# MLP up stage of a decoder layer: two of seven products accumulate in another's bank, the operands' sums move from GpSimd to VectorE, two norms are placed later

### Which function is being tuned?

```python
h = rms_norm(x, norm_mlp_pre[l])
m = jnp.square(jax.nn.relu(h @ w_up[l])) @ w_down[l]
x = x + rms_norm(m, norm_mlp_post[l])
```

### What was edited?

P2 is accumulated in P1's bank: ScalarE still copies P1 out (P6 needs it), and then takes ReLU from the bank that holds P1 + P2, in place of VectorE's addition. P4 is accumulated in P7's bank, so that VectorE's second addition after P7 goes. t3, t4 and their rests are made by VectorE, not GpSimd, in an order given by tables, and the last two norms stand inside the loop over products.

```diff
+SECOND_SUM, SECOND_REST = (0, 1, 5, 6), (2, 3, 4, 7, 8)
+SECOND_DVE = {2: [(0, 0), (0, 1)], 3: [(0, 2), (0, 3)], 4: [(1, 0), (1, 1), (0, 5)], 5: [(1, 2), (0, 6), (0, 4)],
...
+              14: [(2, 7)], 15: [(3, 7)], 16: [(1, 8)], 17: [(2, 8), (3, 8)]}
+SECOND_ACT = {3: [(0, 0), (0, 1)], 4: [(0, 2)], 5: [(1, 0), (1, 1)], 6: [(1, 2), (0, 3)], 7: [(2, 0), (2, 1)], 8: [(2, 2), (0, 4)],
+              9: [(3, 0), (3, 1)], 10: [(3, 2), (1, 3)], 11: [(1, 4), (2, 3)], 12: [(2, 4), (3, 3)], 13: [(3, 4)]}
-SECOND_LAG = 2
+UP_NORM = {0: 6, 3: 7}
-UP_BANK = [(0, 3, 1, 2)[n % 4] if n < 2 * NP else n % 8 for n in range(len(UP))]
+OWN_BANK = [n for n, (_, p) in enumerate(UP) if n >= 2 * NP and p not in ("P2", "P4")]
+UP_BANK = [((0, 3), (1, 2))[n // 4 % 2][n % 2] if n < 2 * NP else
+           OWN_BANK.index(UP_AT[(b, {"P2": "P1", "P4": "P7"}.get(p, p))]) % 8 for n, (b, p) in enumerate(UP)]
# GpSimd: t3, t4 and their rests leave
-            def second_half_sum(j, part):
-            def second_half_rest(j, part):
...
# ScalarE: ReLU straight from the bank of P1 + P2
                 if p == "P2":
-                    relu_square(n, u11_s[block_slot(b)], u11_made)
+                    u = u11_s[block_slot(b)]
+                    act.wait_ge(up_done, n + 1)
...
+                    after(s.activation(u[:], ps[:, UP_BANK[n], :], ACT.Relu))
+                    s.activation(u[:], u[:], ACT.Square).then_inc(u11_made, 1)
# VectorE
+                elif part == 5:
+                    dve.wait_ge(tq_sum, SUM_AT[(j, 1)])
+                    v.tensor_tensor(t3_sum[:, :, cols], t2_sum[:, :, cols], raw_t1[:, 0:4, cols], ALU.subtract).then_inc(tq_sum, 1)
...
-            mlp_norm(6)
-            mlp_norm(7)
...
-                if p == "P1":
+                if p in ("P1", "P2"):
                     return
...
-                    v.tensor_tensor(u11_s[m][:], o, p1_s[m][:], ALU.add).then_inc(up_evac, 1)
...
-                    v.tensor_tensor(u22[:], o, c[:], ALU.add)
-                    v.tensor_tensor(a[:], o, a[:], ALU.add).then_inc(up_evac, 1)
+                    v.tensor_tensor(u22[:], o, c[:], ALU.add).then_inc(up_evac, 1)
...
             for n in range(len(UP)):
                 b, p = UP[n]
+                for x in SECOND_DVE.get(n, []):
+                    second_half(*x)
                 if n + LEAD < len(UP):
                     quad_lo(n + LEAD)
+                if n in UP_NORM:
+                    mlp_norm(UP_NORM[n])
# TensorE
                 if same and UP[same[-1]][1] == "P1":
                     pe.wait_ge(p1_done, UP[same[-1]][0] + 1)
+                elif same and UP[same[-1]][1] == "P2":
+                    pe.wait_ge(u11_made, UP[same[-1]][0] + 1)
                 elif same:
                     pe.wait_ge(up_evac, UP_EVAC[same[-1]])
...
-                                k == 0, k == 3)
+                                k == 0 and p not in ("P2", "P4"), k == 3, p in ("P2", "P4"))
```

More of the change, by code:

```diff
@@ L140 @@
 UP_LAST = {UP_AT[(b, "P4")]: b for b in range(NB)}
-SECOND_HALF = ([(0, 0), (0, 1), (0, 2), (0, 3)] + [x for j in range(1, 4) for x in ((j, 0), (j, 1), (j - 1, 4), (j, 2), (j, 3))]
-               + [(3, 4)])
+SECOND_SUM, SECOND_REST = (0, 1, 5, 6), (2, 3, 4, 7, 8)
+SECOND_DVE = {2: [(0, 0), (0, 1)], 3: [(0, 2), (0, 3)], 4: [(1, 0), (1, 1), (0, 5)], 5: [(1, 2), (0, 6), (0, 4)],
[3 rows of a table added]
+SECOND_ACT = {3: [(0, 0), (0, 1)], 4: [(0, 2)], 5: [(1, 0), (1, 1)], 6: [(1, 2), (0, 3)], 7: [(2, 0), (2, 1)], 8: [(2, 2), (0, 4)],
+              9: [(3, 0), (3, 1)], 10: [(3, 2), (1, 3)], 11: [(1, 4), (2, 3)], 12: [(2, 4), (3, 3)], 13: [(3, 4)]}
+_dve = [x for n in sorted(SECOND_DVE) for x in SECOND_DVE[n]]
+SUM_AT = {x: n + 1 for n, x in enumerate(x for x in _dve if x[1] in SECOND_SUM)}
+REST_AT = {x: n + 1 for n, x in enumerate(x for x in _dve if x[1] in SECOND_REST)}
+HIGH_AT = {x: n + 1 for n, x in enumerate(x for n in sorted(SECOND_ACT) for x in SECOND_ACT[n])}
 UP_TR = {1: 4, 3: 5, 5: 6, 7: 7}
-SECOND_LAG = 2
+UP_NORM = {0: 6, 3: 7}
 UP_MOVING = {"P1": "b11", "P2": "b21", "P3": "b22", "P4": "t4", "P5": "t1", "P6": "t2", "P7": "t3"}
@@ L155 @@
 ENDING = 4
-UP_BANK = [(0, 3, 1, 2)[n % 4] if n < 2 * NP else n % 8 for n in range(len(UP))]
-UP_EVAC = [sum(p != "P1" for _, p in UP[:n + 1]) for n in range(len(UP))]
+OWN_BANK = [n for n, (_, p) in enumerate(UP) if n >= 2 * NP and p not in ("P2", "P4")]
+UP_BANK = [((0, 3), (1, 2))[n // 4 % 2][n % 2] if n < 2 * NP else
+           OWN_BANK.index(UP_AT[(b, {"P2": "P1", "P4": "P7"}.get(p, p))]) % 8 for n, (b, p) in enumerate(UP)]
+UP_EVAC = [sum(p not in ("P1", "P2") for _, p in UP[:n + 1]) for n in range(len(UP))]
 U_MADE = {"a22": 1, "a21": 2, "a12": 3}
@@ L452, in build @@
         hn_ready, hn_tr, hn_raw, hn_hi, hn_lo = (sem(n) for n in ("hn_ready", "hn_tr", "hn_raw", "hn_hi", "hn_lo"))
-        tq_sum, tq_sum_p, tq_hi, tq_lo, tq_lo_p = (sem(n) for n in ("tq_sum", "tq_sum_p", "tq_hi", "tq_lo", "tq_lo_p"))
+        tq_sum, tq_hi, tq_lo = sem("tq_sum"), sem("tq_hi"), sem("tq_lo")
         half_loaded = [sem(f"half_loaded{n}") for n in range(4)]
@@ L800, in _ @@
             for what in POWS:
[L801 to L806, removed]
                 if what == ("down", 4):
@@ L1215, in second_half_hi @@
                         act.wait_ge(sq_done, SQ[("mlp", NT - 1)] + 1)
-                    act.wait_ge(tq_sum, 2 * j + 2)
+                    act.wait_ge(tq_sum, SUM_AT[(j, 1)])
                     src = ps[:, mlp_bank(j + 4) + 1, :].rearrange("p (k c) -> p k c", k=4)
@@ L1219, in second_half_hi @@
                 else:
-                    act.wait_ge(tq_sum, 2 * j + part) if part <= 2 else act.wait_ge(tq_sum_p, 2 * j + part - 2)
+                    act.wait_ge(tq_sum, SUM_AT[(j, SECOND_SUM[part - 1])])
                     dst, src = ((oph[:, 0:4, tok], t1_sum[:, 0:4, tok]), (t2h[:, :, cols], t2_sum[:, :, cols]),
@@ L1272, in copy_p1 @@
                     act.wait_ge(up_evac, UP_EVAC[UP_AT[(b - 2, "P6")]])
-                    act.wait_ge(up_evac, UP_EVAC[UP_AT[(b - 2, "P2")]])
                 s.activation(p1_s[m][:], ps[:, UP_BANK[n], :], ACT.Copy).then_inc(p1_done, 1)
@@ L1285, in u_square @@
                 if p == "P2":
-                    relu_square(n, u11_s[block_slot(b)], u11_made)
+                    u = u11_s[block_slot(b)]
+                    act.wait_ge(up_done, n + 1)
+                    if b >= NP:
+                        act.wait_ge(kept["a11"], 16 * (b - 1))
+                    after(s.activation(u[:], ps[:, UP_BANK[n], :], ACT.Relu))
+                    s.activation(u[:], u[:], ACT.Square).then_inc(u11_made, 1)
                 if p == "P7":
@@ L1324, in _ @@
                     quad_hi(n + LEAD + 1)
[L1325 to L1328, removed]
+                for x in SECOND_ACT.get(n, []):
+                    second_half_hi(*x)
                 if n:
@@ L1884, in second_half @@
                     dve.wait_ge(hn_tr, 2 * (j + 4) + 2)
-                    dve.wait_ge(tq_sum, 2 * j + 1)
+                    dve.wait_ge(tq_sum, SUM_AT[(j, 0)])
                     v.tensor_tensor(t2_sum[:, :, cols], b22, t1_sum[:, 0:4, tok], ALU.subtract).then_inc(tq_sum, 1)
                 elif part == 2:
-                    dve.wait_ge(tq_hi, 5 * j + 1)
+                    dve.wait_ge(tq_hi, HIGH_AT[(j, 0)])
                     v.tensor_tensor(opl[:, 4:8, tok], b22, oph[:, 4:8, tok].bitcast(F32), ALU.subtract).then_inc(tq_lo, 1)
                 elif part == 3:
-                    dve.wait_ge(tq_hi, 5 * j + 2)
+                    dve.wait_ge(tq_hi, HIGH_AT[(j, 1)])
                     v.tensor_tensor(opl[:, 0:4, tok], t1_sum[:, 0:4, tok], oph[:, 0:4, tok].bitcast(F32), ALU.subtract).then_inc(tq_lo, 1)
-                else:
-                    dve.wait_ge(tq_hi, 5 * j + 3)
-                    dve.wait_ge(tq_sum_p, 2 * j + 2)
-                    v.tensor_tensor(t2l[:, :, cols], t2_sum[:, :, cols], t2h[:, :, cols].bitcast(F32), ALU.subtract).then_inc(tq_lo, 1)
+                elif part == 4:
+                    dve.wait_ge(tq_hi, HIGH_AT[(j, 2)])
+                    dve.wait_ge(tq_sum, SUM_AT[(j, 6)])
+                    v.tensor_tensor(t2l[:, :, cols], t2_sum[:, :, cols], t2h[:, :, cols].bitcast(F32), ALU.subtract).then_inc(tq_lo, 1)
+                elif part == 5:
+                    dve.wait_ge(tq_sum, SUM_AT[(j, 1)])
+                    v.tensor_tensor(t3_sum[:, :, cols], t2_sum[:, :, cols], raw_t1[:, 0:4, cols], ALU.subtract).then_inc(tq_sum, 1)
+                elif part == 6:
+                    dve.wait_ge(tq_sum, SUM_AT[(j, 1)])
+                    v.tensor_tensor(t4_sum[:, :, cols], raw_t1[:, 4:8, cols], t2_sum[:, :, cols], ALU.subtract).then_inc(tq_sum, 1)
+                elif part == 7:
+                    dve.wait_ge(tq_hi, HIGH_AT[(j, 3)])
+                    v.tensor_tensor(t3l[:, :, cols], t3_sum[:, :, cols], t3h[:, :, cols].bitcast(F32), ALU.subtract).then_inc(tq_lo, 1)
+                else:
```

(15 more changed lines are left out.)

### What does the profiler show before the change?

One profiled execution on the slowest core, in us unless ns is written; L12 is line 12 of the kernel. 1 busy time (PEld: TensorE's weight loads), 2 busy tenths in 40 slices (PEclk: granted clock), 3 DMA queues, 4 the chain that ended last, 5 costly groups with the idle time before them and its releaser, 6 DMA issues.

```text
span 1457.3 us, 19675 instructions
## 1 busy us (share of the span) xinstructions
PE 1425.0 (98%) x7272; PEld 1191.8 (82%) x7280; DVE 951.2 (65%) x1559; ACT 663.9 (46%) x1298; POOL 91.1 (6%) x132
## 2 busy tenths in 40 slices
PE   9999999999989999999999999999999999999998
PEld 8889888885669988888888877888888788888886
DVE  4883565628877634543553788887776685467898
ACT  6324222327776523532532565444555464444443
POOL 1000000000001101010000360000000000000011
PEclk9999999999999999999999999999999999999999
DMA  9212011102003612311231343665443797766463
GB/s 320 60 30 58 30 30 29 54 5 87 1 1 116 224 70 83 116 59 44 72 102 58 123 131 116 217 202 180 146 151 130 245 355 251 266 219 193 154 231 130
DMA packets 94606, 185.52 MB, mean 127 GB/s; under 512 B 10160, under 2 KB 28592, under 8 KB 92464
## 3 DMA queue, kind: packets, MB, share of 16 engines
q1 hardware_dynamic: 87312, 153.30, 31.0%
q10 hardware_dynamic: 7200, 30.97, 6.4%
HBM read 142.30 MB, written 41.94 MB: 126 GB/s over the span
## 4 chain that ended last, share of the span: by engine, by line
PE 87%; DVE 4%; ACT 3%; issue 3%; DMA 1%; SPq 1%; ACTq 0%; DVEq 0%; POOLq 0%; POOL 0%
PE ps L2180 26%; PE ps L2182 26%; PE ps L2181 26%; PE ps L2381 1%; PE ps L2239 1%; PE ps L2420 1%; PE ps L2322 1%; ACT probs L1009 1%; DMA x_in<-in_x_dram 1%; PE ps L2400 1%; DVE nmax L1658 1%; PE ps L2325 1%; ACT junk L849 0%; PE ps L2340 0%; PE ps L2541 0%
## 5 line engine op out<-in xcount | busy, mean ns | idle before, releaser
L2180 PE MATMUL ps<-wh,oph 128*128 128x512 f32 (+1 forms) x576 | 214.9, 373 | 0.0
L2182 PE MATMUL ps<-wh,opl 128*128 128x512 f32 (+1 forms) x576 | 211.0, 366 | 0.0
L2181 PE MATMUL ps<-wl,oph 128*128 128x512 f32 (+1 forms) x576 | 210.3, 365 | 0.0
L2180 PE MATMUL ps<-d_ring 128*128 128x512 f32 x448 | 174.4, 389 | 2.1 <-DVE d_ring L2054 2.1
L2181 PE MATMUL ps<-d_ring 128*128 128x512 f32 x448 | 174.3, 389 | 0.0
L2182 PE MATMUL ps<-d_ring 128*128 128x512 f32 x448 | 174.3, 389 | 0.0
L776 POOL TENSOR_TENSOR rms<-stat,mhalf 128x1 f32<-128x1 f32 (+2 forms) x59 | 54.6, 926 | 1316.4 <-DVE stat L1389 1294.8
L2182 PEld LDWEIGHTS ps<-wh,opl 128*128 128x128 f32 x576 | 108.1, 188 | 18.0
L2180 PEld LDWEIGHTS ps<-wh,oph 128*128 128x128 f32 x576 | 108.2, 188 | 16.6 <-ACT vt L969 0.2
L2181 PEld LDWEIGHTS ps<-wl,oph 128*128 128x128 f32 x576 | 108.4, 188 | 16.5
L1307 ACT ACTIVATE d_ring<-left_raw 128x512 fp32r<-128x512 f32 x112 | 70.5, 629 | 96.7 <-PE ps L2182 77.5
(11 more groups left out here) (362 smaller groups left out, 2930.0 us busy)
## 6 DMA issues: line engine op xcount, KB each, us to landing
right_raw<-in_w_down_dram SPq DMA_DIRECT2D x128, 256.0 KB, 4.0
u_kept_s<-us SPq DMA_DIRECT2D x64, 256.0 KB, 2.3
left_raw<-u_kept_s SPq DMA_DIRECT2D x64, 256.0 KB, 2.8
w_blk<-in_w_up_blocks_dram ACTq DMA_DIRECT2D x14, 1024.0 KB, 5.9
left_raw<-u_kept_a SPq DMA_DIRECT2D x48, 256.0 KB, 3.1
raw<-in_w_in_dram SPq DMA_DIRECT2D x16, 512.0 KB, 3.9
u_kept_a<-u SPq DMA_DIRECT2D x24, 256.0 KB, 2.3
x_in<-in_x_dram SPq DMA_DIRECT2D x8, 512.0 KB, 9.0
```

What stands on the lines that cost most here:

```text
L2180: te.matmul(o, lh, rh, start=first, stop=False)
L2181: te.matmul(o, lh, rl, start=False, stop=False)
L2182: return te.matmul(o, ll, rh, start=False, stop=last)
```

### How long did it take before?

| what | value |
|---|---|
| median of 3 runs | 1456.95 us (1456.25 to 1458.66) |
| profiled execution, its span | 1459.0 us, 1457.3 us |
| PE (TensorE) busy | 1425.0 us, 98% of the span |
| DVE (VectorE) busy | 951.2 us, 65% |
| ACT (ScalarE) busy | 663.9 us, 46% |
| POOL (GpSimd) busy | 91.1 us, 6% |
| up stage, first product to first of down | 828.2 to 1145.1 us |

### What did the forecast say?

TensorE was taken to bound the MLP's up stage, so only its waits count: 4.7 - 2.05 - 1.7 = +0.95 us, the clock's 1.65 us loss moved, giving 1457.9 us, range 1455.4 to 1460.3.

### Faster or slower?

The edit hardly moved the run time (+0.18%).

The changed kernel takes 1460.9 us (median of 19 runs, 1459.06 to 1462.45), the kernel before 1457.24 us (19 runs, 1456.25 to 1462.0). The ratio is 1.0018 with a 95% interval from 1.0011 to 1.0024, that is 1.6 to 3.5 us slower. The quotient of the two medians is a little larger, 1.0025, because the runs of the kernel before lie in groups (ten from 1456.25 to 1457.24 us, seven from 1458.11 to 1458.79, two near 1462) and its median is the last run of the lowest group; the text goes by the ratio.

The account below looks back on a forecast made before the run.

Parts of the forecast that it names:

- no measurable change: Whole kernel: forecast of 1457.9 us; chance 0.70 of ending within 0.2% of the time before, 0.12 faster, 0.18 slower.
- The new wait at block 0's second product: Up stage: TensorE idles 4.7 us until 839.23, when ScalarE, held behind the last square, has copied the first product out.
- The two old waits: TensorE's up-stage waits, 2.05 us at 843 (fifth product's rest) and 1.7 us at 874 (VectorE's late addition), should go.
- The wait at the start of the down stage: TensorE's 2.1 us stay, as VectorE still ends the last product's addition before the first chunk's rests.
- The clock's loss: Around the first up-stage wait, TensorE at 0.89 of its clock over 15 us: 1.65 us lost, moved, not removed.
- Later pairs have a product of 2.7 us between for the copy: Up stage after block 0: a 2.7 us product gives ScalarE time to copy; the sum adds no wait there.
- VectorE's sixteen operations: VectorE's 16 additional operations of 0.69 us count only where TensorE waits; the sum has no term for them.
- the slower end that was described: Clock held down twice as long, another 1.65 us, and a paired-stretch product waiting about 2 us for VectorE: 1461.5 us.

### Why was the prediction right, and where its sum was short?

The forecast was +0.95 us from 1456.95 us, which gave 1457.9 us with a range from 1455.4 to 1460.3 and the words "no measurable change". The measured ratio of 1.0018, taken of the same 1456.95 us, is +2.6 us or 1459.6 us: inside the range, nearly three times the sum, and measurable, since its interval (1.0011 to 1.0024) is clear of 1. The place and the size of the main wait were forecast rightly. That the rest stayed inside is owed to the width of the range, because two terms of the sum were missing on the same side.

The main cause of the outcome: in the changed kernel the second product of a paired block may not start before ScalarE has copied the first out of the same bank, and ScalarE makes that copy late. TensorE waits 6.75 us for copies in the up stage, where it had waited 3.74 us for VectorE before, and loses 2.2 us to the lower clock in place of 1.7. That is 3.5 us more; the stage is 3.3 us longer, and the runs are 1.6 to 3.5 us slower. With these paired products given banks of their own again, and all the rest of the change kept, the kernel took 0.9973 of the time before (0.9964 to 0.9983), against 1.0018 (1.0011 to 1.0024): the rest of the change gains, and this part of it costs more than the rest gives. It costs this by the place of the copies in ScalarE's queue: with the accumulation kept, and the first two copies and that of block 4 moved ahead in the queue, the kernel took 0.9971 (0.9961 to 0.998).

Point by point:

- The new wait at block 0's second product was forecast at 4.7 us, from the time at which that product had started (834.53) and the end of the copy (839.23). It measured 4.62 us. Moving only the first two copies ahead of the last square brought the kernel from 1.0018 to 0.9977 of the time before (0.9967 to 0.9986); so this wait, with the clock behind it, is the largest part of the cost (the move also takes the two copies ahead of 1.13 us of weights' high parts). The Trainium skill, "PSUM — Partial Sum Buffer", section "Engine vs sequencer instructions", says that ScalarE's queue is strictly first in, first out; the trace agrees: ScalarE sat idle for 3.25 us behind the square's wait, with the copy's product already finished.
- The two old waits were forecast to go, and both went. The one for the fifth product's weights is absent in every kernel that has the moved norms; the rest that it waited for was made at 837.01 us instead of 842.45, before 840 as forecast. The one for VectorE's addition of P1 and P2 went with the addition: where that addition was put back, a wait of 1.3 us for it was there again.
- The wait at the start of the down stage was forecast to stay at 2.1 us, and it measured 2.08 us.
- The clock's loss was forecast to move and keep its size, 1.65 us. It moved, and it grew: from the matmuls' own times it is about 2.2 us in the changed kernel and 1.7 in the one before. By the forecast's measure (15 us times what the granted clock lacks, 0.77 where it was 0.89) it would be 3.45 us, but the first 3.1 us of that stretch are the wait, in which a low clock costs nothing. The Trainium skill, "TensorE: Matmul & The Clock Gate", "Part 1: The HAM clock gate (the "warmup" mystery)", says that the clock is halved after idling; the trace agrees, with ten matmuls at 0.63 us or more after the wait of 4.62 us and none in the stage where that wait was taken away. But it did not follow every pause: after a wait of 2.08 us at the start of the down stage, two of six profiled executions show the lower clock and four do not.
- The step that failed: "Later pairs have a product of 2.7 us between for the copy", by which the sum puts their waits at nothing. The time between is there, but it was compared with the copy's own 0.58 us and not with what stands ahead of it in ScalarE's queue. Before block 4's copy, ScalarE waits 3.09 us for weights that are still being loaded, and then has four operations to do; so TensorE waits 1.88 us at that pair, and 0.25 us at one after it. These 2.1 us and the clock's 0.5 us are what the sum of +0.95 us lacked; with them it is some 3.5 us, as the waits and the clock of the trace give it. With only that copy moved ahead of the weights, 0.46 us of the 2.1 was left, and the ratio was 1.0006 (0.9996 to 1.0015).
- The forecast counted VectorE's sixteen operations as harmless, and named them as part of the way to a slower end. They cost nothing that shows: no wait of the changed kernel's up stage is for VectorE. So the slower end that was described, 1461.5 us by a product waiting for VectorE and twice the clock's loss, is not what happened.

That a pair's copy waits behind a load could have been read from the trace before: ScalarE's copies were there at 864.22, behind an operation that had waited 1.52 us for the same load. The delay had cost nothing there, since nobody needed the copy soon.

### What carries over to other kernels?

Accumulating a second product in the first one's bank saves an addition, but turns the read of the first product into a condition for the second: look up when that read takes place in the reading engine's queue, and what each operation ahead of it waits for, not how long the read lasts. A late operation that costs nothing is not a sign of slack; before making an engine depend on it, find what delays it, and move it ahead of what waits for something else. Where both an addition and a late read are at stake, a bank of its own for the few products at the start can be worth more than the addition. Here it came to the same as moving the late reads ahead in the queue (0.9973 and 0.9971 of the time before), and the runs don't tell the two apart.

### What did the runs show that was not expected?

VectorE's operations had been up to 1.1 us longer while GpSimd ran beside them. Timeline of the kernel before, two rests of the same form and GpSimd's sums:

```profile
869.89 1.74 POOL L784 TENSOR_TENSOR t_sum<-t_sum,raw_t 128x512 f32<-128x512 f32 x1
870.40 1.78 DVE L1896 TENSOR_TENSOR t2l<-t_sum,t2h 128x512 fp32r<-128x512 f32 x1
871.59 1.74 POOL L786 TENSOR_TENSOR t_sum<-raw_t,t_sum 128x512 f32<-128x512 f32 x1
872.10 0.68 DVE L1889 TENSOR_TENSOR opl<-ps,oph 128x512 fp32r<-128x512 f32 x1
...
876.20 0.68 DVE L1896 TENSOR_TENSOR t2l<-t_sum,t2h 128x512 fp32r<-128x512 f32 x1
```

The rest of t2 took 1.78 us beside GpSimd and 0.68 us alone. The operation at 872.10, one of whose inputs is in PSUM (`ps`), took 0.68 us although GpSimd ran beside it. With the sums on VectorE, the same form (L1887 there) took 0.687 us in the mean of four. VectorE has 16 instructions fewer over the whole kernel, some 11 us at 0.69 us each, but is busy 18.1 us less; the slowing beside GpSimd fits the other 7 us, though no run changed this alone. The Trainium skill, "GPSIMD Engine Reference", section "1. Specifications", lists GpSimd's SBUF interfaces as shared with VectorE, with contention for VectorE instructions that have two SBUF inputs, as the rest of t2 has; the durations agree, that of the operation with one input in PSUM too.
